# Ten gate tiles among the steps of the GLA scan, scaled queries cut to the keys that they meet, and a start by token tiles

### What is the reference?

```python
def hybrid_layer(x, cos, sin, norm_mix_w, w_in, b_in, ...):
    h = rms_norm(x, norm_mix_w)
    z = h @ w_in + b_in
    ...

def gla_chunk_scan(q, k, v, g, s0):
    ...
    def step(s, inp):
        qc, kc, vc, gc = inp
        bc = jnp.cumsum(gc, axis=2)
        o_inter = jnp.einsum('bhcd,bhde->bhce', qc * jnp.exp(bc), s)
        diff = bc[:, :, :, None, :] - bc[:, :, None, :, :]
        decay = jnp.exp(jnp.where(causal[:, :, None], diff, -jnp.inf))
        a = jnp.einsum('bhid,bhijd->bhij', qc, kc[:, :, None, :, :] * decay)
        o = o_inter + jnp.einsum('bhij,bhje->bhie', a, vc)
        blast = bc[:, :, -1:, :]
        s_new = jnp.exp(blast[:, :, 0, :])[..., None] * s + jnp.einsum('bhcd,bhce->bhde', kc * jnp.exp(blast - bc), vc)
        return s_new, o
    ...

def gla_mixer(hc, hx, ...):
    ...                                # q, k, v, gate, gf, gb of context (c) and sequence (x)
    oc, sf, sb = gla_bidirectional(qc, kc, vc, gfc, gbc, s0, s0)
    ox, _, _ = gla_bidirectional(qx, kx, vx, gfx, gbx, sf, sb)
    def out(o, gate):
        b, n = gate.shape[:2]
        o = rms_norm_2(o.astype(gate.dtype), o_norm_g).reshape(b, n, GLA_DV)
        return (o * jax.nn.silu(gate)) @ w_out
    return out(oc, gatec), out(ox, gatex)

def second_block(x, c, ctx, ...):      # DEPTH = 2: an MLA layer, then a GLA layer
    for i in range(DEPTH):
        ...
        x = x + gx * yx
    return rms_norm_2(x, final_g)
```

### Which lines change?

- At the start the norm is made tile by tile: a squared sum, a root, a gain row multiplied in, and a turn for each tile. The first weight unit is loaded after two of the four tiles of x, and its split stands between the second and third tile. The first product begins after three tiles were turned; the fourth is turned after its first token tile.
- The gate's weights come in four units of 256 columns, one a head, so the gate has 16 tiles (4 heads x 4 token tiles) of 24 matmuls with 256 columns. Six are made beside the context's states, with four context steps to a tile. Ten stand at fixed places among the entries of the scan's order; each is copied out by ScalarE five entries later, where VectorE copied before.
- In the scan the scaled queries `Qt` of the four key blocks are made over the full 128 columns for two blocks and over 64 for the other two. The product with the keys is made only over the columns that a key block can meet.
- `gla_o` takes the place of x in the on-chip memory. x is stored to DRAM from the key product on, and loaded again before the output product.
- One tile's SiLU of the gate follows the scan's last queries; the other three follow it in the output stage, where VectorE now gates the next tile before it makes the lower part of this one.

```diff
-        self.o = place("gla_o", [P, XT, DM])
-        spare = self.gv[:, XT:T, :].rearrange("p t n -> p (t n)").rearrange("p (a h n) -> p a h n", a=4, h=GH)
-        self.A = [[place(f"gla_A{h}", [P, P])[:, :], spare[:, 0, h, :]] for h in range(GH)]
-        self.Qh = [[place(f"gla_Qh{h}", [P, P])[:, :], spare[:, 1, h, :]] for h in range(GH)]
-        self.Qt = [place(f"gla_Qt{h}", [P, 4, P]) for h in range(GH)]
-        self.Kt = [place(f"gla_Kt{h}", [P, P]) for h in range(GH)]
+        self.o = self.view("gla_o", [P, XT, DM], self.x_at)
+        self.x_again = self.view("x_again", [P, XT, DM], self.hx_at)
+        spare = self.gv[:, XT:T, :].rearrange("p t n -> p (t n)").rearrange("p (h b n) -> p h b n", h=GH, b=GC // GB)
+        self.Qt = [spare[:, h, :, :] for h in range(GH)]
+        self.A = [[self.cum[0][:, h, XT + i, 0:P] for i in range(2)] for h in range(GH)]
+        self.Qh = [[self.cum[1][:, h, XT + i, 0:P] for i in range(2)] for h in range(GH)]
+        self.Kt = [self.gk[:, h, SEQ:SEQ + P] for h in range(GH)]
         for h in range(GH):
-            self.Kd[h].append(spare[:, 2, h, :])
-        assert self.at <= self.base
+            self.Kd[h].append(self.gk[:, h, SEQ + P:SEQ + 2 * P])
...
-        for g in range(2):
-            plan += self.units(f"gla_g{g}", w, 2048 + 512 * g)
+        for h in range(GH):
+            plan += self.units(f"gla_g{h}", w, 2048 + GDV * h, GDV, per=8)
...
+            if i == self.unit_at["gla_k.1"]:
+                self.sp_keep_x(q)
+            if i == self.unit_at["gla_o1.0"]:
+                self.sp_take_x(q)
+            self.sp_weight(q, i)
...
+    def sp_keep_x(self, q):
+        S = self.S
+        for t in range(XT):
+            q.wait_ge(S.added, ("mla", 1, t))
+            q.e.dma_start(self.x_kept[t * P:(t + 1) * P, :], self.x[:, t, :]).then_inc(*S.out_store.of(("kept", t)))
+    def sp_take_x(self, q):
+        S = self.S
+        q.wait_ge(S.product, ("unit", self.unit_at[f"gla_g{GH - 1}"]))
+        for t in self.LATE:
+            q.wait_ge(S.out_store, ("kept", t))
+            q.e.dma_start(self.x_again[:, t, :], self.x_kept[t * P:(t + 1) * P, :]).then_inc(*S.setup_load.of(("again", t)))
...
+            if t == 2:
+                self.sp_weight(q, 0)
             q.e.dma_start(self.x[:, t, :], self.ins["x"][0, t * P:(t + 1) * P, :]).then_inc(*S.setup_load.of(("x", t)))
+        self.sp_weight(q, 1)
...
+        if l == 0:
+            for t in range(XT):
+                if t == 2:
+                    self.act_split(q)
+                self.act_tile_norm(q, st, t, (self.S.setup_load, ("x", t)))
+        self.act_tile_norm_end(q, st)
...
+            for t in range(XT):
+                if t == 2:
+                    self.dve_split(q)
+                q.wait_ge(S.setup_load, "identity")
                 q.wait_ge(S.setup_load, ("x", t))
-                if t > 1:
-                    q.wait_ge(S.square_dve, (st, t - 2))
-                q.e.tensor_tensor_reduce(out=self.mix_junk2[:, :], in0=self.x[:, t, :], in1=self.x[:, t, :], scale=1.0, scalar=0.0,
-                                         op0=ALU.mult, op1=ALU.add, accum_out=self.tiny[:, t:t + 1]).then_inc(*S.square_dve.of((st, t)))
-            q.wait_ge(S.square, (st, 2))
-            q.wait_ge(S.square_dve, (st, 3))
-        q.wait_ge(S.setup_load, "identity")
-        run((self.dve_norm(q, st, self.hx, XT, DM, self.mix_diag, self.cols[:, NORM_MIX:NORM_MIX + 8], range(8), squares), 1))
+                q.wait_ge(S.norm_row_load, st)
+                if t >= 2:
+                    q.wait_ge(S.normed, (st, t - 2, 1))
+                q.e.tensor_tensor(self.gained[t % 2][:, :], self.x[:, t, :], self.gain_row[:, :], ALU.mult).then_inc(*S.dve.of((st, t)))
+                if t == XT - 1:
+                    self.dve_columns(q, 0)
+                self.dve_tile_norm(q, st, t)
+        self.dve_tile_norm_end(q, st)
...
+        for t in range(2 if l else 0, 3):
+            if l == 0 and t == 2:
+                self.pe_columns(q, 0)
+            self.pe_tile_norm(q, ("mix", l), t)
+        if l == 0:
+            self.pe_columns(q, 1)
...
+            if at in self.GATE_IN_SCAN:
+                u, t = self.GATE_IN_SCAN[at]
+                made[u, t] = turn.take()[0]
+                self.scan.append((u, "gate", t, made[u, t]))
+            if at in self.GATE_COPIED:
+                u, t = self.GATE_COPIED[at]
+                self.scan.append((u, "gate copied", t, made[u, t]))
...
+    GATE = [(h, t) for h in range(GH) for t in range(XT)]
+    GATE_BESIDE_CONTEXT = GATE[:6]
+    GATE_IN_SCAN = dict(zip((2, 8, 18, 32, 48, 66, 86, 106, 128, 150), GATE[6:]))
+    GATE_COPIED = {at + 5: tile for at, tile in GATE_IN_SCAN.items()}
+    def pe_gate_tile(self, q, h, t, b):
+        S, (i, kn, hi, lo), tok = self.S, self.weights(f"gla_g{h}"), slice(t * P, (t + 1) * P)
+        q.wait_ge(S.w_lo, i)
+        self.pe_bank(q, b)
+        for k in range(kn):
+            last = self.mm3(q.e, self.ps[:, b, 0:GDV], (self.hx.hi[:, k, tok], self.hx.lo[:, k, tok]), (hi[:, k, :], lo[:, k, :]),
+                            k == 0, k == kn - 1)
+        last.then_inc(*S.product.of((("gla_g", h), t, True)))
+        if t == XT - 1:
+            S.product.also(("unit", i))
+        self.full[b] = [(S.gla_gate, (h, t))]
+    def act_gate_split(self, q, t):
+        if t == 0:
+            self.act_split(q)
+    def act_gate_copied(self, q, h, t, b):
+        q.wait_ge(*self.made(("gla_g", h), t))
+        q.e.activation(self.g_gate[:, t, h * GDV:(h + 1) * GDV], self.ps[:, b, 0:GDV], ACT.Copy).then_inc(*self.S.gla_gate.of((h, t)))
...
+        for h, t in self.GATE_BESIDE_CONTEXT:
+            yield self.pe_gate_tile(q, h, t, t)
     def act_gla_gate(self, q):
-        for g in range(2):
-            yield from self.act_units(q, self.halves(f"gla_g{g}"), XT)
+        for h, t in self.GATE_BESIDE_CONTEXT:
+            self.act_gate_split(q, t)
+            yield self.act_gate_copied(q, h, t, t)
...
+    QUERY_PARTS = ((((0, 2), 0, GC), ((2, 4), GC // 2, GC)), (((2, 4), 0, GC), ((0, 2), 0, GC // 2)))
...
+            if step == "gate":
+                self.pe_gate_tile(q, h, n, b)
+            elif step == "turn":
                 self.pe_turn_keys(q, d, h, ch, self.kd_tile(h, n), b)
...
                 for i in range(GC // GB):
                     block = slice(i * GB, (i + 1) * GB)
-                    m = q.e.matmul(self.ps[block, b, 0:P], self.Kt[h][:, block], self.Qt[h][:, i, :], start=True, stop=True)
+                    at = slice(i * GB, P) if d == 0 else slice(0, (i + 1) * GB)
+                    m = q.e.matmul(self.ps[block, b, at], self.Kt[h][:, block], self.Qt[h][:, i, at], start=True, stop=True)
                 m.then_inc(*S.a_product.of((h, n)))
...
-                q.wait_ge(S.product, ("unit", self.unit_at["gla_g1.1"]))
-                for i in range(GC // GB):
-                    a = q.e.activation(self.Qt[h][:, i, :], cc[:, sh:sh + P], ACT.Exp, scale=sign, bias=self.ref[:, d, h * T + ch, i:i + 1])
+                q.wait_ge(S.state_product, (GH - 1, 1, XT))
+                for blocks, lo, hi in self.QUERY_PARTS[d]:
+                    for i in range(*blocks):
+                        a = q.e.activation(self.Qt[h][:, i, lo:hi], cc[:, sh + lo:sh + hi], ACT.Exp, scale=sign, bias=self.ref[:, d, h * T + ch, i:i + 1])
...
+                if (h, n) == (GH - 1, len(self.CHUNKS) - 1):
+                    self.act_gate_silu(q, self.LATE[0])
             elif step == "keys":
                 self.kd_free(q, h, n)
                 self.act_decayed_keys(q, d, h, ch, self.kd_tile(h, n))
-                if (h, n) == (GH - 1, 0):
-                    self.act_gate_silu(q)
...
-                q.e.tensor_tensor(qt[:, :, :], qt[:, :, :], self.gq[:, h, ch * P:(ch + 1) * P].unsqueeze(1).broadcast_to([P, 4, P]),
-                                  ALU.mult).then_inc(*S.scan_operand.of(("qt", h, n)))
+                for (i, j), lo, hi in self.QUERY_PARTS[d]:
+                    part = qt[:, i:j, lo:hi]
+                    a = q.e.tensor_tensor(part, part, self.gq[:, h, ch * P + lo:ch * P + hi].unsqueeze(1).broadcast_to([P, j - i, hi - lo]), ALU.mult)
+                a.then_inc(*S.scan_operand.of(("qt", h, n)))
...
         self.act_output_root(q, 0)
+        for t in self.LATE[1:]:
+            self.act_gate_silu(q, t)
...
+            if n + 1 < XT:
+                if self.LATE[n + 1] == 0:
+                    self.dve_output_root(q, 1)
+                self.dve_gate_output(q, self.LATE[n + 1])
+            if n == 2:
                 next(products[0])
+            self.dve_output_lower_part(q, n)
...
-        run((self.pe_context_states(q), 2), (self.pe_gla_gate(q), 1))
+        run((self.pe_gla_gate(q), 1), (self.pe_context_states(q), 4))
...
```

More of the change, by code:

```diff
@@ L394, in __init__ @@
         self.tiny = place("tiny", [P, 256])
+        self.x_at = (self.at + 31) // 32 * 32
         self.x = place("x_residual", [P, XT, DM])
```

(136 more changed lines are left out.)

48 lines of the change are left out of this document (13 added, 35 removed).

### Where does the old version spend its time?

How to read it: one execution, slowest core, us unless ns; L and a number is a source line. 1 busy time by engine, 2 the same in 40 slices (tenths; PEclk the granted TensorE clock), 3 DMA queues, 4 the chain that set the end, 5 groups by cost and what they waited for, 6 DMA issues and landing times.

```text
span 2515.9 us, 31448 instructions
## 1 busy us (share of the span) xinstructions
PE 2389.2 (95%) x12615; PEld 1918.6 (76%) x12615; DVE 1280.3 (51%) x2577; ACT 1015.1 (40%) x1841; POOL 347.7 (14%) x411
## 2 busy tenths in 40 slices
PE   7999999999999999999999999999999989999767
PEld 6767777887777867777887777788778777788546
DVE  4364665443343545466543343633666665552584
ACT  3344323432232344433342322443555553373662
POOL 1011000100000102200100000400323343001230
PEclk9999999999999999999999999999999999999889
DMA  4222222333433222222243344321000103122001
GB/s 161 77 67 66 77 92 84 109 118 134 154 115 121 76 90 71 72 83 76 84 142 133 118 151 148 100 73 36 19 19 1 35 18 112 40 91 71 32 10 51
DMA packets 104866, 209.38 MB, mean 83 GB/s; under 512 B 11226, under 2 KB 18281, under 8 KB 104593
## 3 DMA queue, kind: packets, MB, share of 16 engines
q1 hardware_dynamic: 92736, 168.31, 20.2%
q0 software_dynamic: 11984, 39.06, 4.8%
HBM read 205.21 MB, written 2.15 MB: 82 GB/s over the span
## 4 chain that ended last, share of the span: by engine, by line
PE 81%; DVE 10%; ACT 5%; issue 2%; DMA 1%; POOL 1%; SPq 0%; DVEq 0%; ACTq 0%; POOLq 0%
PE ps L740 23%; PE ps L742 22%; PE ps L741 22%; DVE w_lo L713 2%; PE ps L2620 2%; PE ps L2641 2%; PE ps L2042 1%; PE ps L2492 1%; PE ps L1324 1%; PE ps L1346 1%; ACT w_hi L702 1%; PE ps L1697 1%; PE ps L1334 1%; PE ps L910 1%; ACT gla_Qt L3263 1%
## 5 line engine op out<-in xcount | busy, mean ns | idle before, releaser
L713 DVE TENSOR_TENSOR w_lo<-w_stage,w_hi 128x1024 fp32r<-128x1024 f32 (+4 forms) x328 | 378.0, 1194 | 528.3 <-ACT w_hi L702 526.1
L702 ACT ACTIVATE w_hi<-w_stage 128x1024 fp32r<-128x1024 f32 (+4 forms) x328 | 313.5, 1004 | 447.6 <-PE ps L742 447.6
L740 PE MATMUL ps<-hx_hi,w_hi 128*128 128x512 f32 (+2 forms) x1080 | 428.3, 397 | 2.7 <-DVE hx_lo L875 2.7
L741 PE MATMUL ps<-hx_lo,w_hi 128*128 128x512 f32 (+2 forms) x1080 | 416.3, 385 | 0.0
L742 PE MATMUL ps<-hx_hi,w_lo 128*128 128x512 f32 (+2 forms) x1080 | 416.0, 385 | 0.0
L740 PEld LDWEIGHTS ps<-hx_hi,w_hi 128*128 128x128 f32 (+1 forms) x1080 | 202.2, 187 | 59.2 <-issue 18.9
L742 PEld LDWEIGHTS ps<-hx_hi,w_lo 128*128 128x128 f32 (+1 forms) x1080 | 202.3, 187 | 42.8
L741 PEld LDWEIGHTS ps<-hx_lo,w_hi 128*128 128x128 f32 (+1 forms) x1080 | 202.6, 188 | 40.9 <-issue 1.4
L740 PE MATMUL ps<-w_hi,hx_hi 128*128 128x512 f32 (+1 forms) x512 | 206.6, 404 | 0.0
L740 PE MATMUL ps<-w_hi,hidden_hi 128*128 128x512 f32 x512 | 202.3, 395 | 0.0
L742 PE MATMUL ps<-w_hi,hidden_lo 128*128 128x512 f32 x512 | 199.6, 390 | 0.0
(11 more groups left out here) (477 smaller groups left out, 4184.4 us busy)
## 6 DMA issues: line engine op xcount, KB each, us to landing
w_stage<-in_w_ff SPq DMA_DIRECT2D x64, 1024.0 KB, 5.4
w_stage<-in_w_in SPq DMA_DIRECT2D x44, 1024.0 KB, 5.0
ada_stage<-in_ada_w POOLq DMA_DIRECT2D x24, 1024.0 KB, 5.6
w_stage<-in_gla_w_in SPq DMA_DIRECT2D x12, 1024.0 KB, 5.0
w_stage<-in_w_out SPq DMA_DIRECT2D x8, 1024.0 KB, 5.1
w_stage<-in_mla_w_in SPq DMA_DIRECT2D x6, 1024.0 KB, 5.2
w_stage<-in_w_proj_att SPq DMA_DIRECT2D x4, 1024.0 KB, 5.0
w_stage<-in_w_proj_mlstm SPq DMA_DIRECT2D x4, 1024.0 KB, 5.1
```

The costliest lines, as they stand in the source:

```text
L702: q.e.activation(hi[:, k, :], self.staged(i)[:, k, :], ACT.Copy).then_inc(*S.w_hi.of(part))
L713: q.e.tensor_tensor(lo[:, k, :], self.staged(i)[:, k, :], hi[:, k, :].bitcast(F32), ALU.subtract).then_inc(*S.w_lo.of(part))
L740: e.matmul(out, a[0], b[0], start=start, stop=False)
L741: e.matmul(out, a[0], b[1], start=False, stop=False)
```

### What were the times without the change?

| | |
|---|---|
| median of 3 runs | 2520.93 us (2519.66 to 2521.38) |
| profiled execution | 2517.73 us, span 2515.9 us |
| PE busy | 2389.2 us (95% of the span) |
| PEld busy | 1918.6 us (76%) |
| DVE busy | 1280.3 us (51%) |
| ACT busy | 1015.1 us (40%) |
| POOL busy | 347.7 us (14%) |
| DMA | 209.38 MB, mean 83 GB/s |

### What was predicted before the run?

TensorE was taken to bound nearly all of the span, with three idle stretches; start -5, context -22, scan +3 and output -3 sum to -27 us, so 2494 us, range 2482 to 2507.

### Did it help?

The kernel now needs 1.2% less time.

The changed kernel takes 2489.91 us (median of 4, 2489.05 to 2490.82), the kernel before 2520.44 us in the same series: 0.9879 of it, with a 95% interval of 0.9862 to 0.9896, or 30.5 us less. The forecast was 2494 us. The profiled spans are 2515.9 and 2487.1 us, 28.8 us apart.

What follows compares the result with a forecast made beforehand.

Steps and rivals of the forecast that it cites:

- the scan: From the context stage to the gated norm, 96 us: ten gate tiles add 29 us to TensorE, yet only 3 us longer.
- the SiLU: In the scan: 3.89 us and its table load leave the chain, set against the added gate tiles; no separate gain given.
- the start: Kernel start: first product near 21 instead of 29.15 us, one tile's turn of 2.5 us still to come; 5 us gained.
- The context stage: 2301.6 to 2348.9 us: ten gate tiles leave, 29 us; 22 us counted as gained, since context steps form chains over five engines.
- The output stage: Gating the next tile before this one's lower part hides some 4 us; two SiLU table loads give part back; 3 us gained.
- The queries: In the scan: 384 instead of 512 columns save a little on both ScalarE and VectorE; no separate size given.
- The strongest rival: All 29 us return as scan length, splits and copies hold up ScalarE, start gains nothing: about 2528 us; slower given 0.03.

### Why the time came out near the forecast, and which step missed

Measured were 30.5 us less (2520.44 to 2489.91 us), forecast 27. The time fell because the output gate's tiles were moved out of a stage that TensorE filled, a start that left TensorE idle was shortened, and the gate's SiLU left the scan; no single part makes the saving. By runs that change one part each, the stages give: the move of ten gate tiles 9.0 us net; the new start 8.1; the SiLU taken out of the scan 6.3; the output stage's order 4.4; the shorter queries 3.7. That is 31.5, and 2.8 go back: with all sixteen tiles of 256 columns beside the context that stage takes 56.6 us, where the eight products of 512 columns took 53.8. This leaves 28.7 of the 28.8 us between the two profiled spans. Each part is the difference of two profiled runs, and the scan of two kernels with the same GLA layer differed by 1.3 us, so a sum that closes to 0.1 is in part luck.

The step that failed is the scan. The prediction had it 3 us longer in all, with most of the ten tiles' 29 us in TensorE's idle time. It got 8.1 us longer, and that hides more: with the tiles all beside the context the scan takes 85.8 us, with ten of them inside 104.4. They cost it 18.6 us. With seven eighths of their matmuls left out it takes 92.7, so 11.7 us are TensorE's work itself and 6.9 us the splits, the copies and what is left of the matmuls. Idle time of TensorE in the scan was mostly not free: a gate tile of 2.9 us stands in TensorE's queue ahead of the short products that ScalarE, VectorE and GpSimd wait for. The traces show such waits (engine and what it made <- what it waited for: us in total, times, longest), first with all tiles beside the context, then in the kernel after:

```profile
ACT gla_o L3360 <- PE ps L3315: 4.9, 8, 1.3
```

```profile
ACT gla_o L3360 <- PE ps L3315: 8.1, 10, 2.5
```

All listed waits of the three engines for TensorE in the scan add up to 18.7 us with the tiles beside the context, 35.8 with ten of them in the scan, and 17.6 with these ten thinned to an eighth. In the chain that ended last the gate's matmuls are 22.3% of the scan, 23 us. What ScalarE and VectorE lose in these waits is hardly made up, probably because each had over 70 us of work in the 86 without the tiles (GpSimd had 31).

Right in kind: the SiLU. It was taken for a stop on the chain, 3.89 us and its table load. There are two table loads, one into the SiLU and one back out of it. Put back into the scan it made it 6.3 us longer, against 1.28 + 3.89 + 1.28 us in its chain. The Trainium skill, "ScalarE: Activation LUTs", section "What ACT_TABLE_LOAD costs", gives about 1283 ns for a table load whatever the set, and the trace agrees with 1.28 us; the drain of about 1380 ns that it adds is not seen here, since the load starts 0.02 us after the end of the instruction before it, and the SiLU 0.01 us after the load's end.

Right in kind, too small in size: the start, forecast 5 and measured 8.1 us. The first product came at 19.5 us, forecast near 21, and the fourth tile's turn took 1.78 us, forecast 2.5. A third part was not foreseen, TensorE's clock. Before, TensorE stood idle from 24.4 to 28.8 us, apart from two short products, and the first product's matmuls then followed each other every 0.43 us for over 4 us. From the chain of the kernel before, and its busy times by stretch with the granted clock third from the end:

```profile
29.67 0.43 PE ps L741
...
33.08 0.43 PE ps L740
33.51 0.24 PE ps L741
```

```profile
25.00:29.00 4.00, 0.49 (x3) 0.37 (x3) 3.31 (x5) 3.31 (x4) 0.00 (x0) 0.70 0.00 0
29.00:33.00 4.00, 4.00 (x11) 3.13 (x11) 3.33 (x18) 0.23 (x1) 1.79 (x6) 0.50 0.86 274
```

After, the turns run nearly up to the product, the granted clock is 1.00 from 19.5 to 60 us, and the spacing is 0.23 us from the second matmul on. The Trainium skill, "TensorE: Matmul & The Clock Gate", section "What's actually happening", has the same two levels, 1.2 GHz after idleness and 2.4 GHz once busy; the trace agrees, with 0.50 after the idle stretch and 1.00 later. Ten matmuls at 0.43 instead of 0.23 us are 2 us. So 9.6 us from the earlier product, less 1.8 for the turn, and 2 from the clock make an estimate of 9.8 us, and the first hidden activation of the first MLP does start 9.9 us earlier (461.4 us against 471.3). In all seven profiled runs with the new start it starts 8.0 to 10.0 us earlier; the 8.1 us are what is left of it at the last query copy of the GLA. The start alone, on the kernel before, made it 9.7 us faster by its median.

The context stage was forecast 22 us shorter and got 24.8 shorter. It was full before, with TensorE busy for 53.4 of 53.8 us, and it stayed full: with four context steps to a gate tile, TensorE is busy for 27.8 of its 29.0 us. The output stage was forecast 3 us shorter and got 4.1 shorter; the SiLUs moved into it, for which the forecast took 1 us off, cost nothing there, 66.8 us with them and 66.9 without. The queries were said to save a little: 3.7 us of the scan.

So the total was close in part by luck: the scan was forecast 5 us too short, and the gains of the start, the context stage and the output stage together 7 us too small. The strongest rival, 2528 us, had all 29 us come back as scan length and nothing gained at the start. It fell, but two thirds of it were true for the tiles taken alone. Had the tiles cost the scan all 29 us instead of 18.6, with the rest as measured, the time would by estimate have been near 2500 us.

### What carries over to other kernels?

Idle time of an engine inside a chain over several engines is no free room for work in its queue: price it by a run with the added work thinned. Here 29 us of matmuls moved out of a full stage saved 27.6 there and cost 18.6 in the scan. A long piece of work on the engine that carries a loop, with table loads on both sides, cost its whole length there and nothing one stage later; look for such pieces first. Shrinking small instructions paid little: a quarter of the elements was 8% of ScalarE's time in those lines, and one VectorE instruction split in two gained nothing in the busy time of its own line.

### What did the runs show of the hardware that was not expected?

TensorE's clock held better with the tiles in the scan: the granted clock was 0.86 over the scan before, 0.92 with no tile in a scan without the SiLU, 0.91 with the ten tiles thinned to an eighth, and 0.98 with ten full ones. So the added matmuls may have paid a part of their price back; how much was not measured.

Kernels with the same instructions up to the GLA layer reached its last query copy at different times: between 2283.6 and 2290.4 us in the seven profiled runs with the new start, the kernel after at 2286.9. From there on, stages that do the same work repeated better: the output stage took 66.7, 66.7, 66.8, 66.9 and 67.4 us, and the scan of before 96.3 and 97.6. Differences under 4 us are therefore read from stages, and not from spans.
